# Twelve row dots moved from VectorE to a GpSimd product and a ScalarE sum in an eight-core decoder trunk

## Chip, cores and metric

The kernel runs on all 8 cores of one Trainium2 chip; each core computes 64 of the 512 output rows with the halo that they need. The metric is the device time of the slowest core, in microseconds (us).

## The reference, cut to what the change touches

```
c_act = jax.nn.silu(c)                                    # (1, 1024)
for l in range(2):
    mod = (c_act @ ada_w[l] + ada_b[l])[:, None, :]       # ada_w[l]: (1024, 6144)
    sh1, sc1, g1, sh2, sc2, g2 = jnp.split(mod, 6, axis=-1)
    h = rms_norm(x, norm1_w[l]) * (1 + sc1) + sh1
    ...                                                   # mixers, x = x + g1 * (merged @ w_out[l])
    h2 = rms_norm(x, norm2_w[l]) * (1 + sc2) + sh2
    x = x + g2 * conv_ffn(h2, ffn_w_gate[l], ffn_w_up[l], ffn_conv_w[l], ffn_conv_b[l], ffn_w_down[l])
return rms_norm(x, final_norm_w)
```

The product `c_act @ ada_w` is computed as dots along the row: 128 columns of `ada_w` lie on the 128 partitions as a tile of 128x1024, and each row is multiplied with the same 1024 values of `c_act` and summed. 80 such tiles (0 to 79) are loaded while layer 0 runs.

## The kernel before

Weights stream in as blocks of up to 8 k-tiles by 256 columns (1 MB) through one DMA queue of SyncE, which issues in program order and waits where a buffer is not yet free. The 80 tiles of `ada` go through the same queue, between the blocks, into a ring of six buffers (ADA); tile t waits for the sum of tile t-6. In layer 0 the down projection (D, four users of three blocks each, l=0) is "halved": ScalarE rounds a block to WH three blocks ahead (L962), VectorE makes the rest WL = WS - WH two blocks ahead (L1193), and TensorE multiplies with both (L739, L740). VectorE makes the dots of a block right behind its WL (L1205), and four dots fall in each of the first three D users. When a D user is done, VectorE adds it into X (L1484), ScalarE squares the two new tiles of X (L970), and VectorE adds the squares up (L1217) before it goes on to the next WL. Every engine works in the order of its own program.

Of the kernel before, what the change touches and what calls it, by code (L numbers as in the profile page):

```python
# [31 lines left out]
DT = D // P  # L32
# [57 lines left out]
ADA_FIRST = 2  # L90
ADA_TILES = (ADA_GROUPS - ADA_FIRST) * DT
SH1, SC1, G1, SH2, SC2, G2 = range(6)

# [159 lines left out]
def parts_ahead(u, ahead):  # L255

    return [b + ahead for b in u.blocks] if u is not None else []
# [17 lines left out]
def trunk_kernel(nc, x, positions, consts, cols, cond, condc, weights, ada0, ada, sinks, ln, mixw, mixb, fnw, out):  # L275
# [185 lines left out]
    with ExitStack() as ctx:  # L461
        def sem(name):
            return ctx.enter_context(nc.semaphore(name))
# [14 lines left out]
        condc_in, condc_ready = sem("condc_in"), sem("condc_ready")  # L478
        ada_loaded = [sem(f"ada_loaded{n}") for n in range(ADA_RING)]
        ada_sum = sem("ada_sum")  # L480
        sq_ready, sq_added = sem("sq_ready"), sem("sq_added")
        nt_scaled, h_pre, h_hi, h_plain, h_ready = sem("nt_scaled"), sem("h_pre"), sem("h_hi"), sem("h_plain"), sem("h_ready")
        k_rope, v_raw, v_trans = sem("k_rope"), sem("v_raw"), sem("v_trans")
# [85 lines left out]
        @block.sync  # L569
        def _(sp):  # L570
            def load_scale(k):
                if k >= START_RING:
                    sp.wait_ge(scale_sum, k - START_RING + 1)
                sp.dma_start(ADA0[:, 0, k % START_RING], ada0[SC1 * DT + k]).then_inc(scale_in[k % START_RING], 16)

            def load_shift(k):
                if k >= START_RING:
                    wait_shift(sp, k - START_RING)
                sp.dma_start(ADA0[:, 1, k % START_RING], ada0[SH1 * DT + k]).then_inc(shift_in[k % START_RING], 16)

            def load_block(b):
                kt = blocks[b][3]
                sp.dma_start(WS[w_slot[b]][:, 0:kt], weights[offsets[b]:offsets[b + 1]]
                             .rearrange("(p k n) -> p k n", p=P, k=kt)).then_inc(w_loaded[w_slot[b]], 16)

            sp.dma_start(COND[0:1, :], cond).then_inc(cond_in, 16)
            for h in range(2):
                k = slice(h * DT // 2, (h + 1) * DT // 2)
                sp.dma_start(X[:, k], x[:, k]).then_inc(x_in[h], 16)
            load_scale(0)  # L590
            load_scale(1)
            load_shift(0)
            load_scale(2)
            load_block(0)
            for k in range(3, DT):
                load_scale(k)
                load_shift(k - 2)
            load_shift(DT - 2)
            load_shift(DT - 1)
            for b, (l, kind, i, kt) in enumerate(blocks):  # L600
                if b == 0:
                    continue
                if (l, kind, i) == (0, "ZV", 3):
                    sp.wait_ge(shift_ready, DT)
                    sp.dma_start(LN[0][:], ln[0:1].to_broadcast([P, 2, SGU])).then_inc(ln_in, 16)
                if (l, kind, i) == (0, "Q", 0):
                    sp.dma_start(MIXB[0][:], mixb[0:1, :, 0:NM[0]].to_broadcast([P, GROUPS, NM[0]])).then_inc(mix_in, 16)
                    sp.dma_start(MIXW[:], mixw[0]).then_inc(mix_in, 16)
                if (l, kind, i, b) == (0, "D", 0, first_b[0, "D", 0]):

                    sp.wait_ge(w_done, first_b[0, "O", 3] + 1)
                    sp.wait_ge(mw_ready, 4)
                    sp.dma_start(LN[1][:], ln[1:2].to_broadcast([P, 2, SGU])).then_inc(ln_in, 16)
                    sp.dma_start(MIXB[1][:], mixb[1:2, :, 0:NM[1]].to_broadcast([P, GROUPS, NM[1]])).then_inc(mix_in, 16)
                    sp.dma_start(MIXW[:], mixw[1]).then_inc(mix_in, 16)
                for t in range(ADA_TILES):
                    if tile_load[t] == b:

                        if t >= ADA_RING:
                            sp.wait_ge(ada_sum, t - ADA_RING + 1)  # L620
                        sp.dma_start(ADA[:, t % ADA_RING], ada[t]).then_inc(ada_loaded[t % ADA_RING], 16)
                if (l, kind, i) == (DEPTH - 1, "G", 6):

                    sp.wait_ge(w_done, first_b[DEPTH - 1, "O", 3] + 1)
                    for h in range(2):
                        sp.dma_start(FNW[h * OWN:(h + 1) * OWN, :], fnw[h:h + 1].to_broadcast([OWN, HALF])).then_inc(fnw_in, 16)
                if w_after[b] is not None:
                    sp.wait_ge(w_done, w_after[b] + 1)
                if w_slot[b] in ada_slots and w_count[b] == 1:
                    sp.wait_ge(ada_sum, ADA_TILES)  # L630
                load_block(b)
                if b == first_b[0, "ZV", 3]:
                    sp.dma_start(CST[:, C_VALID:], consts[:, C_VALID:]).then_inc(masks_in, 16)
                    sp.dma_start(SINK[:].rearrange("p l t h -> p (l t h)"), sinks.to_broadcast([P, DEPTH * HEADS])).then_inc(sinks_in, 16)
            for h in range(2):
                c = slice(h * HALF // 2, (h + 1) * HALF // 2)
                sp.wait_ge(fin_ready, h + 1)
                sp.dma_start(out[:, c], FIN[:, c]).then_inc(out_stored, 16)
            sp.wait_ge(out_stored, 32)
# [310 lines left out]
        def _(act):  # L950
            A = nc.scalar.activation

            def hi(b):
                if b >= len(blocks):
                    return
                kt = blocks[b][3]
                if b not in pieces:
                    return
                wait_loaded(act, b)
                if pieces.index(b) >= SPLIT:  # L960
                    act.wait_ge(w_done, pieces[pieces.index(b) - SPLIT] + 1)
                A(WH[:, piece(b), 0:kt], WS[w_slot[b]][:, 0:kt], ACT.Copy).then_inc(w_hi, 1)  # L962

            def squares(nn, k):
                c0 = norm_start(nn)
                if nn == 0:
                    act.wait_ge(x_in[2 * k // DT], 16)
                if k >= 2:
                    act.wait_ge(sq_added, nn * (DT - 2) + k - 1)
                A(SQ[:, k % 2, 0:COLS_X - c0], X[:, k, c0:], ACT.Square).then_inc(sq_ready, 1)  # L970
# [171 lines left out]
            for u in users + [None]:  # L1142
                if last is not None:
                    copy_out(last)
                if older is not None and (older.kind == "G" or put_off(older)):
                    late(older)
                ahead = parts_ahead(u, HI_AHEAD)
                soon = last is not None and (last.kind in ("RMS", "NORM", "O", "D") or last.kind == "G" and last.l == 0)
                if soon and last is not users[0]:
                    consume(last)  # L1150
                if ahead[:1] == [HI_AHEAD]:
                    ahead = list(range(1, HI_AHEAD)) + ahead
                if ahead:
                    ahead, held = held + ahead, []
                if ends_stage(u) or u is not None and u.kind == "KV" and u.l == 0:
                    held = [ahead.pop()]
                for b in ahead[:1]:
                    hi(b)
                if last is not None and not soon:
                    consume(last)  # L1160
                if last is not None and last.kind == "UP" and not put_off(last):
                    late(last)
                for b in ahead[1:]:
                    hi(b)
                for w in u.steps if u is not None else []:
                    if w < UNITS[u.l]:
                        exponentials(u.l, w)
                    if 0 <= w - 2 < UNITS[u.l]:
                        prob_copy(u.l, w - 2)
                    if 0 <= w - 3 < UNITS[u.l]:  # L1170
                        attn_out(u.l, w - 3)
                last, older = u, last
# [3 lines left out]
        def _(dve):  # L1176
# [17 lines left out]
                                    ALU.subtract).then_inc(w_lo, 1)  # L1194

            def dots(b):
                for t in range(ADA_TILES):
                    if tiles[t] == b:
                        ada_dot(t)

# [167 lines left out]
            def consume(u):  # L1368
                l, i, s, n = u.l, u.i, u.slot, NM[u.l]
                two = slice(2 * i, 2 * i + 2)  # L1370
                if u.kind == "ADA":
                    dve.wait_ge(ada_sum, DT * (i - ADA_FIRST + 1))
                    c = (i % 6) * DT
                    ins = v.tensor_tensor(MOD[:, i // 6, c:c + DT], ADA_SUM[:, i * DT:(i + 1) * DT],
                                          COL[:, (i // 6) * V_LAYER + V_ADAB + c:][:, 0:DT], ALU.add)
# [245 lines left out]
        def _(pool):  # L1621
# [23 lines left out]
            for b, (l, kind, i, kt) in enumerate(blocks):  # L1645

                if (kind, i) == ("U", 3):
                    mix_weights(l, 0)
                elif kind == "GA" and i < 3:
                    mix_weights(l, i + 1)  # L1650


def core_constants(core):
# [121 lines left out]
```

## Time and profile before

| | before |
|---|---|
| time, runs of the kernel | 661.81 us and 733.47 us (median 697.64 us) |
| time of the profiled execution | 660.7 us |
| its span on the slowest core (core 4) | 658.8 us |
| spans of the eight cores | 652.4 to 658.8 us |
| PE (TensorE) busy | 611.9 us, 93% |
| DVE (VectorE) busy | 397.2 us, 60% |
| ACT (ScalarE) busy | 219.8 us, 33% |
| POOL (GpSimd) busy | 17.3 us, 3% |
| DMA | 197.04 MB, mean 299 GB/s |
| D of layer 0, on PE | 387.9 to 444.7 us |

Busy is the time in which the engine's instructions ran, and the share is of the span. The time of an execution is a little more than the span, which runs from the first to the last instruction of one core. One of the two runs was in a slower state of the chip; the profiled execution was not.

### The profile page before, as it was taken

The page shows a single profiled execution, that of the slowest core. Times are in us where ns is not written, and L with a number is a line of the kernel's source. Part 1 is how long each engine was busy: PE and PEld are TensorE (multiplying, and loading weights), DVE is VectorE, ACT ScalarE, POOL GpSimd, SP SyncE. Part 2 cuts the span into 40 slices and gives each one's busy share as a digit, 9 for nine tenths or more (in the row PEclk, how much of TensorE's full clock was granted, in tenths as well). Part 3 has the DMA queues.
Part 4 walks back from the last instruction along what each step waited for, and adds up shares of the span by engine and source line. Part 5 has one row for each costly group of instructions (what it writes and reads, how often), then busy time and mean ns, then how long its engine had stood idle before and what let it go on. Part 6 is the DMA issues. An engine that isn't in the chain of part 4 may idle for free.

```text
span 658.8 us, 13297 instructions; the slowest of 8 cores (652.4 to 658.8 us)
## 1 busy us (share of the span) xinstructions
PE 611.9 (93%) x5578; PEld 561.2 (85%) x5578; DVE 397.2 (60%) x895; ACT 219.8 (33%) x466; POOL 17.3 (3%) x30
## 2 busy tenths in 40 slices
PE   6389999999999999599999979987999999989996
PEld 3379999988889999499999979886998899877773
DVE  3797548888768554788898879864155411231212
ACT  3353331233322100376667465313032320122212
POOL 0000001021000000000000100000000100000000
PEclk9669999999999999889999989997999999979999
DMA  8979899998899999747767899999999999999970
GB/s 237 339 242 322 308 319 345 315 359 264 259 334 339 346 317 343 271 154 242 250 238 267 245 342 344 310 343 347 345 345 317 346 333 310 342 322 342 335 269 17
DMA packets 36541, 197.04 MB, mean 299 GB/s; under 512 B 5377, under 2 KB 6017, under 8 KB 19714
## 3 DMA queue, kind: packets, MB, share of 16 engines
q1 hardware_dynamic: 35762, 195.80, 89.1%
q8 instruction: 44, 0.72, 0.4%
q10 hardware_dynamic: 720, 0.39, 0.3%
q14 instruction: 15, 0.12, 0.1%
HBM read 195.92 MB, written 0.26 MB: 298 GB/s over the span
## 4 chain that ended last, share of the span: by engine, by line
PE 77%; DMA 11%; DVE 7%; issue 2%; ACT 1%; SPq 0%; ACTq 0%; DVEq 0%
PE PS L759 40%; PE PS L739 11%; DMA ADA<-ada 8%; PE PS L740 5%; PE PS L777 3%; PE PS L793 3%; PE PS L685 3%; DMA WS<-weights 2%; PE PS L902 2%; PE PS L901 2%; PE PS L903 2%; PE PS L712 2%; PE PS L914 2%; DMA CST<-consts 1%; PE PS L696 1%
## 5 line engine op out<-in xcount | busy, mean ns | idle before, releaser
L759 PEld LDWEIGHTS PS<-HF,WS 128*64 128x64 f32 (+1 forms) x2164 | 183.3, 163 | 21.3 <-issue 17.8
L759 PE MATMUL PS<-HF,WS 128*64 128x66 f32 (+3 forms) x2164 | 192.8, 266 | 5.0 <-ACT HF L1016 3.1
L1205 DVE CUSTOM_DVE_ANT_0 ADA<-ADA,COND 128x1024 f32<-128x1024 f32 x80 | 96.4, 1227 | 33.6 <-DMA ADA<-ada 33.2
L739 PE MATMUL PS<-H,WH 128*128 128x392 f32 x352 | 104.0, 366 | 4.1 <-DVE H L1320 4.1
L740 PE MATMUL PS<-H,WL 128*128 128x196 f32 x352 | 89.5, 254 | 0.0
L1193 DVE TENSOR_TENSOR WL<-WS,WH 128x2048 fp32r<-128x2048 f32 (+1 forms) x39 | 86.8, 2229 | 4.4 <-ACT WH L962 4.3
L962 ACT ACTIVATE WH<-WS 128x2048 fp32r<-128x2048 f32 (+1 forms) x39 | 72.6, 1868 | 37.9 <-DMA WS<-weights 37.9
L739 PEld LDWEIGHTS PS<-H,WH 128*128 128x128 f32 x352 | 66.9, 190 | 4.8 <-issue 4.6
L740 PEld LDWEIGHTS PS<-H,WL 128*128 128x128 f32 x352 | 68.1, 193 | 0.0
L739 PE MATMUL PS<-FF,WH 128*128 128x388 f32 x176 | 52.9, 371 | 7.1 <-DVE WL L1193 3.6
L1498 DVE SCALAR_TENSOR_TENSOR CV<-PS,COL,CV 128x194 f32<-128x194 f32 (+1 forms) x88 | 24.8, 344 | 51.0 <-ACT CV L1062 51.0
L1104 ACT ACTIVATE SM<-SM,NMX 128x257 f32<-128x257 f32 (+2 forms) x48 | 22.4, 468 | 87.1 <-DVE NMX L1547 87.1
L740 PE MATMUL PS<-FF,WL 128*128 128x194 f32 x176 | 45.0, 256 | 0.0
L739 PEld LDWEIGHTS PS<-FF,WH 128*128 128x128 f32 x176 | 33.9, 193 | 8.0 <-issue 5.2
L1062 ACT ACTIVATE CV<-PS,COL 128x194 f32<-128x194 f32 (+1 forms) x44 | 17.8, 456 | 57.2 <-issue 31.6
L740 PEld LDWEIGHTS PS<-FF,WL 128*128 128x128 f32 x176 | 34.5, 196 | 0.0
L759 PE MATMUL PS<-YS,WS 128*64 128x66 f32 (+2 forms) x336 | 34.1, 273 | 0.0
L759 PEld LDWEIGHTS PS<-YS,WS 128*128 128x128 f32 (+1 forms) x336 | 32.0, 165 | 1.4 <-issue 0.5
L759 PE MATMUL PS<-M,WS 128*64 128x66 f32 (+2 forms) x336 | 32.9, 272 | 0.2 <-DVE M L1469 0.2
L759 PEld LDWEIGHTS PS<-M,WS 128*128 128x128 f32 (+1 forms) x336 | 31.9, 165 | 1.0 <-DVE M L1469 0.5
L759 PE MATMUL PS<-YA,WS 128*64 128x66 f32 (+2 forms) x336 | 32.7, 272 | 0.0
L759 PEld LDWEIGHTS PS<-YA,WS 128*128 128x128 f32 (+1 forms) x336 | 31.9, 165 | 0.6
(167 smaller groups left out, 756.4 us busy)
## 6 DMA issues: line engine op xcount, KB each, us to landing
WS<-weights SPq DMA_DIRECT2D x129, 1024.0 KB, 13.3
ADA<-ada SPq DMA_DIRECT2D x96, 512.0 KB, 13.5
WS<-weights SPq DMA_DIRECT2D x4, 768.0 KB, 14.3
LN<-ln SPq DMA_DIRECT2D x2, 1024.0 KB, 11.1
X<-x SPq DMA_DIRECT2D x2, 648.0 KB, 7.8
MIXW<-mixw SPq DMA_DIRECT2D x2, 512.0 KB, 17.2
CST<-consts SPq DMA_DIRECT2D x1, 930.0 KB, 17.4
MIXB<-mixb SPq DMA_DIRECT2D x1, 784.0 KB, 17.8
```

The costliest lines, as they stand in the source:

```text
L685: mm(dst, QF[:, t, qb * P:qb * P + q], KP[:, :, qb * P:qb * P + kw], start=True, stop=True).then_inc(s_ready, 1)
L739: mm(dst, WH[:, w, k, wc], x2, start=done + k == 0, stop=False)
L740: ins = mm(dst[:, 0, :], WL[w_slot[b]][:, k, wc], x2[:, 0, :], start=False, stop=last)
L759: ins = mm(PS[p0:p0 + width, 2 * u.slot + j, 0:n], WS[w_slot[b]][:, k, c:c + width], src[:, done + k, c0:c0 + n], start=done + k == 0, sto ...
L777: ins = mm(PS[h * OWN:(h + 1) * OWN, 2 * u.slot, 0:P], src[:, done + k, c0:c0 + OWN], WS[w_slot[b]][:, k, h * P:(h + 1) * P], start=done + ...
L793: ins = mm(PS[h * OWN:(h + 1) * OWN, 2 * DOWN_SLOT, 0:HALF], FF[u.l][:, 2 * u.i + k, 0:OWN], w[:, k * D + h * HALF:k * D + (h + 1) * HALF] ...
L962: A(WH[:, piece(b), 0:kt], WS[w_slot[b]][:, 0:kt], ACT.Copy).then_inc(w_hi, 1)
L1062: ins = A(CV[:, i % 2, a, 0:NO[l]], result(u)[:, a, HALO:], ACT.Identity, bias=column(l, V_CB + 2 * i + a), scale=column(l, V_CW + HALO * ...
L1104: ins = A(c, c, ACT.Exp, bias=NMX[0:q, n % 2, h:h + 1], accum_out=DEN[0:q, n % 2, h:h + 1])
L1193: v.tensor_tensor(WL[w_slot[b]][:, 0:kt], WS[w_slot[b]][:, 0:kt], WH[:, piece(b), 0:kt], ALU.subtract).then_inc(w_lo, 1)
L1205: v.tensor_tensor_reduce(tile, tile, COND[:], 1.0, 0.0, ALU.mult, ALU.add, accum_out=ADA_SUM[:, n:n + 1]).then_inc(ada_sum, 1)
L1498: ins = v.scalar_tensor_tensor(c, result(u)[:, a, tap:tap + NO[l]], w, c, ALU.mult, ALU.add)
```

## The change

Tiles 68 to 79, whose dots fall in the down projection of layer 0, are no longer summed by VectorE. GpSimd multiplies the tile with COND in place as soon as it has landed; ScalarE then passes over the tile with an accumulating Identity, which leaves the sum in the same column of ADA_SUM. On ScalarE the four sums of a D user stand behind that user's three rounding passes (L962) and ahead of the squares that follow the user. The waits of the loads, of the block loads that reuse the ring's memory and of the modulation columns are changed to count both kinds of dots. Nothing else changes.

```diff
...
 ADA_FIRST = 2
 ADA_TILES = (ADA_GROUPS - ADA_FIRST) * DT
 SH1, SC1, G1, SH2, SC2, G2 = range(6)
+LATE_TILES = 12
+EARLY_TILES = ADA_TILES - LATE_TILES
...
         condc_in, condc_ready = sem("condc_in"), sem("condc_ready")
         ada_loaded = [sem(f"ada_loaded{n}") for n in range(ADA_RING)]
         ada_sum = sem("ada_sum")
+        late_product, late_sum = sem("late_product"), sem("late_sum")
         sq_ready, sq_added = sem("sq_ready"), sem("sq_added")
         nt_scaled, h_pre, h_hi, h_plain, h_ready = sem("nt_scaled"), sem("h_pre"), sem("h_hi"), sem("h_plain"), sem("h_ready")
         k_rope, v_raw, v_trans = sem("k_rope"), sem("v_raw"), sem("v_trans")
...
                 for t in range(ADA_TILES):
                     if tile_load[t] == b:
-                        if t >= ADA_RING:
+                        if t >= ADA_RING + EARLY_TILES:
+                            sp.wait_ge(late_sum, t - ADA_RING - EARLY_TILES + 1)
+                        elif t >= ADA_RING:
                             sp.wait_ge(ada_sum, t - ADA_RING + 1)
                         sp.dma_start(ADA[:, t % ADA_RING], ada[t]).then_inc(ada_loaded[t % ADA_RING], 16)
                 if (l, kind, i) == (DEPTH - 1, "G", 6):
...
                 if w_after[b] is not None:
                     sp.wait_ge(w_done, w_after[b] + 1)
                 if w_slot[b] in ada_slots and w_count[b] == 1:
-                    sp.wait_ge(ada_sum, ADA_TILES)
+                    sp.wait_ge(ada_sum, EARLY_TILES)
+                    sp.wait_ge(late_sum, LATE_TILES)
                 load_block(b)
                 if b == first_b[0, "ZV", 3]:
                     sp.dma_start(CST[:, C_VALID:], consts[:, C_VALID:]).then_inc(masks_in, 16)
...
                     act.wait_ge(w_done, pieces[pieces.index(b) - SPLIT] + 1)
                 A(WH[:, piece(b), 0:kt], WS[w_slot[b]][:, 0:kt], ACT.Copy).then_inc(w_hi, 1)
+            def late_dots(u):
+
+                for t in range(EARLY_TILES, ADA_TILES):
+                    if tiles[t] in parts_ahead(u, LO_AHEAD):
+                        tile, n = ADA[:, t % ADA_RING], ADA_FIRST * DT + t
+                        act.wait_ge(late_product, t - EARLY_TILES + 1)
+                        A(tile, tile, ACT.Identity, accum_out=ADA_SUM[:, n:n + 1]).then_inc(late_sum, 1)
+
             def squares(nn, k):
                 c0 = norm_start(nn)
                 if nn == 0:
...
                     late(last)
                 for b in ahead[1:]:
                     hi(b)
+                late_dots(u)
                 for w in u.steps if u is not None else []:
                     if w < UNITS[u.l]:
                         exponentials(u.l, w)
...
                                     ALU.subtract).then_inc(w_lo, 1)
             def dots(b):
-                for t in range(ADA_TILES):
+                for t in range(EARLY_TILES):
                     if tiles[t] == b:
                         ada_dot(t)
...
                 l, i, s, n = u.l, u.i, u.slot, NM[u.l]
                 two = slice(2 * i, 2 * i + 2)
                 if u.kind == "ADA":
-                    dve.wait_ge(ada_sum, DT * (i - ADA_FIRST + 1))
+                    dve.wait_ge(ada_sum, min(DT * (i - ADA_FIRST + 1), EARLY_TILES))
+                    if DT * (i - ADA_FIRST + 1) > EARLY_TILES:
+                        dve.wait_ge(late_sum, DT * (i - ADA_FIRST + 1) - EARLY_TILES)
                     c = (i % 6) * DT
                     ins = v.tensor_tensor(MOD[:, i // 6, c:c + DT], ADA_SUM[:, i * DT:(i + 1) * DT],
                                           COL[:, (i // 6) * V_LAYER + V_ADAB + c:][:, 0:DT], ALU.add)
...
                     mix_weights(l, 0)
                 elif kind == "GA" and i < 3:
                     mix_weights(l, i + 1)
+                for t in range(EARLY_TILES, ADA_TILES):
+                    if tiles[t] == b:
+                        tile = ADA[:, t % ADA_RING]
+                        pool.wait_ge(ada_loaded[t % ADA_RING], 16 * (t // ADA_RING + 1))
+                        if t == EARLY_TILES:
+                            pool.wait_ge(cond_ready, 1)
+                        g_.tensor_tensor(tile, tile, COND[:], ALU.mult).then_inc(late_product, 1)
 def core_constants(core):
```

`parts_ahead(u, LO_AHEAD)` gives the blocks two ahead of those of user u:

```
LO_AHEAD = 2
def parts_ahead(u, ahead):
    return [b + ahead for b in u.blocks] if u is not None else []
```

## Rows read from the trace of the kernel before

**Rows 1.** Waits from 380 to 450 us: engine, line, releaser: us, times, longest

```profile
PE PS L739 <- DVE WL L1193: 3.6, 3, 1.4
...
DVE ADA L1205 <- DMA ADA<-ada: 4.3, 5, 2.2
```

**Rows 2.** Chain that ended last, from 384 to 452 us: start, us, what

```profile
415.52 20.06 DMA ADA<-ada
...
438.19 0.38 ACT SQ L970
...
439.33 1.76 DVE WL L1193
```

**Rows 3.** Groups by line, whole span: busy us, mean ns | idle before, releaser

```profile
L1205 DVE CUSTOM_DVE_ANT_0 ADA<-ADA,COND 128x1024 f32<-128x1024 f32 x80 | 96.4, 1227 | 33.6 <-DMA ADA<-ada 33.2
...
L962 ACT ACTIVATE WH<-WS 128x2048 fp32r<-128x2048 f32 (+1 forms) x39 | 72.6, 1868 | 37.9 <-DMA WS<-weights 37.9
...
L1635 POOL TENSOR_TENSOR MWM<-MIXW,CST 128x256 f32<-128x256 f32 (+4 forms) x24 | 16.3, 709 | 499.6 <-DMA MIXW<-mixw 316.7 <-PE PS L914 182.8
```

## The prediction

> The change acts only in the down projection of layer 0. TensorE is busy there almost throughout; it lost 3.6 us in three waits for VectorE's WL [rows 1]. That is all the stage can give back, about 0.5% of 661 us. Twelve dots of 1.23 us leave VectorE, 14.7 us of its work [rows 3], with 4.3 us of waits for landing tiles [rows 1].
>
> But the landing tile stays on the path, by another engine. Before, the last tile landed at 435.6, and dot, addition into X, squares and WL followed one another until WL began at 439.33, so 3.7 us after landing; WL ended at 441.1, where TensorE waited [rows 2]. After, ScalarE has the sums ahead of the squares, and VectorE must have the squares before that WL. GpSimd took 709 ns for at most 256 columns [rows 3], so by estimate 2.8 us for 1024; ScalarE's pass took 1.87 us for 2048 columns, so about 1.0 us for 1024 [rows 3]. Landing to WL is then 2.8 + 1.0 for product and sum, plus the 1.1 us from squares to WL [rows 2], or 4.9 us: WL and the end of the stage come 1.2 us later. The two waits inside the stage roughly cancel: WL behind the squares comes about 1 us later, the next one, no longer behind two dots, earlier; TensorE meets the same last WL in any case. The loads wait a few us more for sums, but the queue has 20 us between issue and landing [rows 2], so landings should hold. Behind the stage nothing changes, so the sum is 661 + 1.2, about 662 us.
>
> The strongest way to the other side is that last tiles land earlier or GpSimd needs under 1.6 us, so that TensorE's three waits shrink and up to 3.6 us come back: 658 us. Against it, a GpSimd slowed to twice the estimate by VectorE's traffic would give 665 us.
>
> I predict 662 us, with a range of 657.5 to 667 us. Faster by over 2%: 0.01; within 2%: 0.95; slower by over 2%: 0.04.

## The result, and the profile after

The change made the kernel slower. In the table the stage is the down projection of layer 0 on TensorE, from the first to the last start of its WH matmuls.

| | before | changed |
|---|---|---|
| ratio of the times, 95% interval | 1 | 1.0184 [1.0158, 1.0209] |
| time of the profiled execution | 660.7 us | 666.57 us |
| span on its slowest core | 658.8 us | 664.7 us |
| span, mean of eight cores | 655.3 us | 661.6 us |
| the stage, mean of eight cores | 56.4 us | 62.1 us |
| TensorE's waits for WL there, mean of eight cores | 3.3 us | 7.1 us |

The ratio rests on two timed executions, 673.68 and 674.39 us, in which two neighbouring cores set the time, with spans of 671 to 673 us at a granted clock of 0.912 to 0.917, while the other six spanned 657 to 665 us as in the profiled execution. So the stage accounts for 5.7 of the 6.2 us by which the spans of the profiled execution grew, and not for the whole ratio, which stands for 12 us.

The page of the changed kernel, parts 1 and 5 (busy us, mean ns of one | idle before, releaser). These lines answer to [rows 3]:

```profile
PE 615.9 (93%) x5578; PEld 565.5 (85%) x5578; DVE 399.4 (60%) x871; ACT 232.9 (35%) x490; POOL 52.2 (8%) x42
...
L1208 DVE TENSOR_TENSOR WL<-WS,WH 128x2048 fp32r<-128x2048 f32 (+1 forms) x39 | 95.5, 2460 | 4.3 <-ACT WH L968 4.2
L1220 DVE CUSTOM_DVE_ANT_0 ADA<-ADA,COND 128x1024 f32<-128x1024 f32 x68 | 81.5, 1223 | 24.8 <-DMA ADA<-ada 24.7
...
L1674 POOL TENSOR_TENSOR ADA<-ADA,COND 128x1024 f32<-128x1024 f32 x12 | 35.4, 2962 | 244.9 <-DMA ADA<-ada 244.9
```

VectorE lost twelve dots, 96.4 - 81.5 = 14.9 us of work, and yet its busy time rose from 397.2 to 399.4 us: what it still does became longer. The groups of VectorE from 388 to 446 us, before (core 4) and then after (core 5), show where:

```profile
L1193 DVE TENSOR_TENSOR WL<-WS,WH 128x2048 fp32r<-128x2048 f32 x7 | 16.0, 2284 | 0.0
L1484 DVE SCALAR_TENSOR_TENSOR X<-PS,MOD,X 128x194 f32<-128x194 f32 x16 | 5.6, 409 | 3.8 <-PE PS L740 3.8
L1217 DVE TENSOR_TENSOR ACC<-ACC,SQ 128x194 f32<-128x194 f32 x5 | 1.8, 362 | 1.2 <-ACT SQ L970 0.9
```

```profile
L1208 DVE TENSOR_TENSOR WL<-WS,WH 128x2048 fp32r<-128x2048 f32 x7 | 24.8, 3571 | 0.0
L1232 DVE TENSOR_TENSOR ACC<-ACC,SQ 128x194 f32<-128x194 f32 x5 | 6.6, 1313 | 3.2 <-ACT SQ L984 2.9
L1501 DVE SCALAR_TENSOR_TENSOR X<-PS,MOD,X 128x194 f32<-128x194 f32 x12 | 4.2, 404 | 0.0
```

The passes with both inputs in SBUF grew (WL from 2284 to 3571 ns, the adds from 362 to 1313 ns); the addition into X, whose first input is in PSUM, stayed at 0.40 us.

TensorE's waits in the same stretch of the changed kernel (core 5; us, times, longest), to be read beside [rows 1], and the place of the longest, by windows (us; busy time and instructions of PE, PEld, DVE, ACT and POOL; granted clock, DMA share, GB/s):

```profile
PE PS L745 <- DVE WL L1208: 5.7, 3, 3.7
```

```profile
408.00:412.00 4.00, 4.00 (x30) 4.00 (x29) 0.99 (x1) 3.92 (x7) 2.35 (x2) 1.00 1.03 301
412.00:416.00 4.00, 0.63 (x5) 0.39 (x3) 3.90 (x3) 4.00 (x3) 2.73 (x3) 1.00 0.99 352
416.00:420.00 4.00, 3.64 (x17) 3.64 (x18) 4.00 (x2) 3.43 (x7) 2.55 (x1) 0.71 1.02 349
420.00:424.00 4.00, 4.00 (x26) 4.00 (x26) 4.00 (x6) 0.00 (x0) 3.37 (x1) 0.86 0.95 302
```

TensorE stood for 3.7 us, and behind that wait the granted clock was 0.71 and 0.86. At a clock of 1.00 four busy microseconds held 30 of these matmuls; at 0.71 there were 17 in 3.64 busy us, and at 0.86 there were 26 in 4.00.

What led to that wait is told by the timelines of GpSimd, ScalarE and VectorE (core 5; start, us, line and operation, idle before):

```profile
405.62 2.40 POOL L1674 TENSOR_TENSOR ADA<-ADA,COND 128x1024 f32<-128x1024 f32 x1 [2.03 <-DMA ADA<-ada]
409.67 4.76 POOL L1674 TENSOR_TENSOR ADA<-ADA,COND 128x1024 f32<-128x1024 f32 x2 [1.65 <-DMA ADA<-ada]
```

```profile
408.05 1.06 ACT L976 ACTIVATE ADA<-ADA 128x1024 f32<-128x1024 f32 x1 [3.27 <-POOL ADA L1674]
409.02 0.18 ACT L976 ACTIVATION_READ_ACCUMULATOR ADA<-ADA 128x1 f32 x1
409.22 1.28 ACT L1068 ACT_TABLE_LOAD   x1
410.51 0.20 ACT L1068 ACTIVATE ROOT<-EPSC 128x1 f32<-128x1 f32 x1
410.62 0.61 ACT L984 ACTIVATE SQ<-X 128x194 f32<-128x194 f32 x2
```

```profile
405.67 1.39 DVE L1501 SCALAR_TENSOR_TENSOR X<-PS,MOD,X 128x194 f32<-128x194 f32 x4
411.01 1.18 DVE L1229 COPY ACC<-SQ 128x194 f32<-128x194 f32 x1 [3.95 <-ACT SQ L984]
412.29 2.35 DVE L1232 TENSOR_TENSOR ACC<-ACC,SQ 128x194 f32<-128x194 f32 x1
414.56 8.34 DVE L1208 TENSOR_TENSOR WL<-WS,WH 128x1536 fp32r<-128x1536 f32 x3
```

The same place before (core 4), on ScalarE and on VectorE:

```profile
400.94 1.28 ACT L1054 ACT_TABLE_LOAD   x1
407.35 0.61 ACT L970 ACTIVATE SQ<-X 128x194 f32<-128x194 f32 x2
```

```profile
404.66 1.22 DVE L1205 CUSTOM_DVE_ANT_0 ADA<-ADA,COND 128x1024 f32<-128x1024 f32 x1 [0.18 <-DMA ADA<-ada]
407.73 0.26 DVE L1214 COPY ACC<-SQ 128x194 f32<-128x194 f32 x1 [0.53 <-ACT SQ L970]
408.10 0.36 DVE L1217 TENSOR_TENSOR ACC<-ACC,SQ 128x194 f32<-128x194 f32 x1
408.38 1.75 DVE L1193 TENSOR_TENSOR WL<-WS,WH 128x1536 fp32r<-128x1536 f32 x1
```

From the landing of the tile to the WL that TensorE waits for it was 408.38 - 404.66 = 3.7 us before and 414.56 - 405.62 = 8.9 us after. Two parts make up the 5.2 us. Landing to squares grew from 2.7 to 5.0 us: product, sum, and a table load that before lay in ScalarE's idle time and now stands behind the sum. Squares to WL grew from 1.0 to 3.9 us: the copy and the add, 0.26 and 0.36 us alone, took 1.18 and 2.35 us, and ended with GpSimd's products (the two that began at 409.67 ended at 414.43, the add at 414.64). The addition into X ran through a product at its usual speed.

The last tile, for which the forecast had made its sum, went another way (core 5, GpSimd, ScalarE and VectorE):

```profile
435.69 2.94 POOL L1674 TENSOR_TENSOR ADA<-ADA,COND 128x1024 f32<-128x1024 f32 x1 [1.46 <-DMA ADA<-ada]
```

```profile
438.66 1.06 ACT L976 ACTIVATE ADA<-ADA 128x1024 f32<-128x1024 f32 x1 [3.10 <-POOL ADA L1674]
442.12 0.62 ACT L984 ACTIVATE SQ<-X 128x194 f32<-128x194 f32 x2 [2.31 <-DVE X L1501]
```

```profile
430.23 10.55 DVE L1208 TENSOR_TENSOR WL<-WS,WH 128x1536 fp32r<-128x1536 f32 x3
440.70 1.39 DVE L1501 SCALAR_TENSOR_TENSOR X<-PS,MOD,X 128x194 f32<-128x194 f32 x4
443.27 1.75 DVE L1208 TENSOR_TENSOR WL<-WS,WH 128x1536 fp32r<-128x1536 f32 x1
```

Product and sum were done at 439.8, but the squares waited 2.3 us more for the addition into X, which stood behind three WL passes of 10.55 us together, where one of 1536 and two of 2048 columns take 1.75 + 2 x 2.28 = 6.3 us alone. From landing to WL it was 443.27 - 435.69 = 7.6 us.

### The profile page after: what moved, and what is told of

Its sections match the earlier page's. It is cut to its first block, busy times and chain, and to the rows that moved or that the text cites. A ratio compares the mean times of both kernels' runs of the same rounds, so it can differ in the third digit from the quotient of the medians.

```text
span 664.7 us, 13312 instructions; the slowest of 8 cores (656.2 to 664.7 us)
## 1 busy us (share of the span) xinstructions
PE 615.9 (93%) x5578; PEld 565.5 (85%) x5578; DVE 399.4 (60%) x871; ACT 232.9 (35%) x490; POOL 52.2 (8%) x42
## 4 chain that ended last, share of the span: by engine, by line
PE 80%; DMA 8%; DVE 6%; issue 3%; ACT 1%; POOL 1%; ACTq 0%; SPq 0%; DVEq 0%
PE PS L765 40%; PE PS L745 14%; PE PS L746 6%; DMA ADA<-ada 4%; PE PS L783 3%; PE PS L799 3%; PE PS L691 3%; DMA WS<-weights 2%; PE PS L908 2%; PE PS L907 2%; PE PS L909 2%; PE PS L718 2%; PE PS L920 2%; DMA CST<-consts 2%; PE PS L702 1%
## 5 line engine op out<-in xcount | busy, mean ns | idle before, releaser
L1208 DVE TENSOR_TENSOR WL<-WS,WH 128x2048 fp32r<-128x2048 f32 (+1 forms) x39 | 95.5, 2460 | 4.3 <-ACT WH L968 4.2
L1220 DVE CUSTOM_DVE_ANT_0 ADA<-ADA,COND 128x1024 f32<-128x1024 f32 x68 | 81.5, 1223 | 24.8 <-DMA ADA<-ada 24.7
L745 PE MATMUL PS<-FF,WH 128*128 128x388 f32 x176 | 55.7, 385 | 8.4 <-DVE WL L1208 5.7
L1674 POOL TENSOR_TENSOR ADA<-ADA,COND 128x1024 f32<-128x1024 f32 x12 | 35.4, 2962 | 244.9 <-DMA ADA<-ada 244.9
L745 PEld LDWEIGHTS PS<-FF,WH 128*128 128x128 f32 x176 | 35.6, 202 | 9.3 <-DVE WL L1208 5.4
L746 PEld LDWEIGHTS PS<-FF,WL 128*128 128x128 f32 x176 | 36.2, 206 | 0.0
L1652 POOL TENSOR_TENSOR MWM<-MIXW,CST 128x256 f32<-128x256 f32 (+4 forms) x24 | 15.9, 692 | 226.0 <-PE PS L920 130.7
```

The lines of the kernel that those rows point to most:

```text
L745: mm(dst, WH[:, w, k, wc], x2, start=done + k == 0, stop=False)
L746: ins = mm(dst[:, 0, :], WL[w_slot[b]][:, k, wc], x2[:, 0, :], start=False, stop=last)
L1208: v.tensor_tensor(WL[w_slot[b]][:, 0:kt], WS[w_slot[b]][:, 0:kt], WH[:, piece(b), 0:kt], ALU.subtract).then_inc(w_lo, 1)
L1220: v.tensor_tensor_reduce(tile, tile, COND[:], 1.0, 0.0, ALU.mult, ALU.add, accum_out=ADA_SUM[:, n:n + 1]).then_inc(ada_sum, 1)
L1674: g_.tensor_tensor(tile, tile, COND[:], ALU.mult).then_inc(late_product, 1)
```

## The experiments

Two theories stood against each other, and the stage is again the down projection of layer 0. **Lock:** a GpSimd product that reads SBUF and a VectorE pass with two SBUF inputs (and the copy) exclude each other, so the products lengthen WL. **Chain:** product and sum stand ahead of the squares in ScalarE's order, and VectorE's next WL stands behind the squares.

| kernel | ratio to before, 95% | the stage, mean of eight cores |
|---|---|---|
| changed kernel again | none; 665.46 us in its profiled execution | 61.7 us |
| products added to the kernel before | 1.0223 [1.008, 1.0366] | 68.9 us |
| products replaced by memsets | 1.002 [0.9983, 1.0058] | 57.9 us |
| sums behind the squares | 1.0042 [1.0023, 1.0062] | 58.2 us |
| memsets, and sums behind the squares | 0.9949 [0.9934, 0.9963] | 52.7 us |

**The changed kernel again.** No edit.

> The changed kernel unaltered, to stand beside the three others on one chip. Lock theory (a GpSimd product that reads SBUF and a VectorE instruction with two SBUF inputs exclude each other) and chain theory (product and sum before the squares) both expect the measured outcome again: 6 us or more above the kernel before (ratio 1.01 to 1.02), the down projection of layer 0 about 61 us long on TensorE against 56, and WL passes of 2048 columns with a mean near 3.6 us there against 2.28.

Its profiled execution took 665.46 us, its stage 61.7 us, and the seven WL passes of 2048 columns had a mean of 3916 ns on its slowest core. Its three timed executions took 676.03 to 688.67 us, with two or four cores at a granted clock of 0.909 to 0.933, and gave no ratio. The stage repeats.

**Products beside the unchanged kernel.**

```diff
+    SIDE = place("SIDE", [P, D], F32, over)
...
+                if nn == 2 and k == 0:
+                    dve.wait_ge(side_done, 12)
...
+                for t in range(ADA_TILES - 12, ADA_TILES):
+                    if tiles[t] == b:
+                        if t > ADA_TILES - 12:
+                            pool.wait_ge(side_done, t - (ADA_TILES - 12))
+                        pool.wait_ge(ada_loaded[t % ADA_RING], 16 * (t // ADA_RING + 1))
...
+                        g_.tensor_tensor(SIDE[:], COND[:], COND[:], ALU.mult).then_inc(side_done, 1)
```

> The kernel before, with its VectorE dots in place, plus twelve GpSimd products of 128x1024 (COND times COND into spare memory), each started when its ada tile has landed; nobody in the down projection waits for them. They are added work and their result is unused. Lock theory: WL passes of 2048 columns and the two-input adds stretch by up to a product (2 to 2.5 us each where they meet), TensorE waits for WL several us longer, and the kernel is 4 to 10 us slower than before (ratio 1.006 to 1.015). Chain theory: nobody waits for the products, so WL stays at 2.28 us and the time stays within 1 us of before.

The added wait of VectorE stands behind the stage, ahead of the norm that reuses the memory of SIDE, and by then the last product had ended over 20 us ago (core 5). The ratio was 1.0223 [1.008, 1.0366], a wide interval of two executions, 674.0 and 681.22 us; in the second, the profiled one, cores 4 and 5 had a granted clock of 0.914 and 0.917. The stage, the firmer number, grew by 12.5 us to 68.9, and it was as long, about 69 us, in the mean of the other six cores. VectorE's timeline (core 5), whose order of passes is that of the kernel before:

```profile
428.87 3.97 DVE L1195 TENSOR_TENSOR WL<-WS,WH 128x2048 fp32r<-128x2048 f32 x1
432.76 1.21 DVE L1207 CUSTOM_DVE_ANT_0 ADA<-ADA,COND 128x1024 f32<-128x1024 f32 x1
...
433.90 3.97 DVE L1195 TENSOR_TENSOR WL<-WS,WH 128x2048 fp32r<-128x2048 f32 x1
437.80 2.91 DVE L1207 CUSTOM_DVE_ANT_0 ADA<-ADA,COND 128x1024 f32<-128x1024 f32 x1
```

Products that nobody in the stage waits for make WL 3.97 us long (on core 0 too, at its longest), and the dot too, 2.91 in place of 1.21 us. The lock is real and by itself more than enough; chain theory's "within 1 us" fell. The loss was larger than expected. The dots met the lock as well, and TensorE's waits for WL were 10.2 us against 3.3 before, which is about 7 of the 12.5 us; the granted clock of the stage, 0.82 on cores 4 and 5 and 0.88 to 0.95 on the others against 0.94 to 1.00 before, goes with the rest, whose shares were not measured apart.

**Memsets in place of the products.**

```diff
-                        g_.tensor_tensor(tile, tile, COND[:], ALU.mult).then_inc(late_product, 1)
+                        link(g_.memset(tile, 0.0))
+                        link(g_.memset(tile, 0.0))
+                        g_.memset(tile[:, 0:HALF], 0.0).then_inc(late_product, 1)
```

> The changed kernel with each GpSimd product replaced by two memsets of the tile and one of half of it (about 2.8 us in all by the 0.36 us that a memset of 324 columns took), so that GpSimd reads no SBUF while ScalarE still waits as long for it. The modulation columns of these twelve tiles are then their bias alone. Chain theory: as slow as the changed kernel, 6 us above before. Lock theory: WL is back at 2.28 us and the ratio to before is 0.998 to 1.004; what is left above before is the price of the chain, which this theory puts at 1 to 2 us.

The ratio was 1.002 [0.9983, 1.0058] and the stage 57.9 us. The group of WL from 388 to 446 us (core 0):

```profile
L1208 DVE TENSOR_TENSOR WL<-WS,WH 128x2048 fp32r<-128x2048 f32 x6 | 13.5, 2284 | 0.1
```

GpSimd was busy about as long for each tile as with a product (0.96 + 0.96 + 0.53 us and the gaps, 2.6 us from first start to last end) and ScalarE waited for it, but WL was back at 2.28 us. Taking the lock away took 4.2 of the 5.7 us that the stage had grown. This profiled execution took 701.11 us, with cores 4 to 7 at a granted clock of 0.886 to 0.917; on cores 0 to 3 alone the stage was 58.4 us, against 62.2 in the changed kernel, so 3.8 us. TensorE's longest wait for WL, 3.4 us on core 0 and up to 3.6 on the others, was left.

**Sums behind the squares.**

```diff
                 if soon and last is not users[0]:
                     consume(last)
+                if last is not None:
+                    late_dots(last)
...
-                late_dots(u)
```

> The changed kernel with ScalarE's four sums of a down user put behind the squares of that user in place of ahead of them; products and sums unchanged. Chain theory: squares no longer wait for the landing tile, the 3.3 us wait of ScalarE and the 4 us wait of VectorE for squares go, and the time comes back to within 2 us of before. Lock theory: WL passes stay near 3.6 us, and half or more of the loss stays (ratio 1.005 or more).

The ratio was 1.0042 [1.0023, 1.0062] and the stage 58.2 us. WL from 388 to 446 us (core 7), and TensorE's waits (core 0; us, times, longest):

```profile
L1209 DVE TENSOR_TENSOR WL<-WS,WH 128x2048 fp32r<-128x2048 f32 x8 | 27.4, 3450 | 4.6 <-ACT WH L968 4.6
```

```profile
PE PS L745 <- DVE WL L1209: 5.2, 4, 2.1
```

WL stayed long, 3450 ns, so the lock was as strong as ever; yet 3.9 of the 5.7 us came back, and the longest wait fell to 2.1 us on this core, 3.0 on any. VectorE's wait for the first squares fell from 3.95 to 0.53 us. The lock theory's expectation held for WL and missed the time, of which it wanted a ratio of 1.005 or more; the chain theory wanted the time within 2 us of before, and the ratio is 2.8 us, with an interval of 1.5 to 4.1. Neither theory alone tells the loss.

**Both edits together.**

The two diffs above.

> The changed kernel with both edits together: memsets in place of the twelve GpSimd products, and ScalarE's four sums behind the squares of the down user. The modulation columns of these tiles are then their bias alone. If lock and chain meet in one wait and each is needed for it, as the two single edits suggest (either took 4 us of the 5.7 us that the down projection had grown, so they do not add), this one takes little more than one of them: the down projection of layer 0 is 55 to 57 us on TensorE and the ratio to before 0.996 to 1.002. If lock and chain were separate losses of 4 us each, the stage would fall to about 54 us and the ratio below 0.996, since the twelve dots have also left VectorE.

The ratio was 0.9949 [0.9934, 0.9963] and the stage 52.7 us, below the 55 to 57 us that the first reading had and near the 54 us of the second: the two causes nearly add. The lock cost 62.1 - 57.9 = 4.2 us with the chain there and 58.2 - 52.7 = 5.5 us without it; the chain cost 62.1 - 58.2 = 3.9 us with the lock and 57.9 - 52.7 = 5.2 us without it. VectorE's waits there (core 0):

```profile
DVE X L1502 <- PE PS L746: 9.7, 2, 7.3
DVE WL L1209 <- ACT WH L968: 8.1, 2, 4.9
```

VectorE now waits for TensorE and for WH, and TensorE's waits for WL are 0.9 us in the mean of the cores. A product without the lock was not tried; the memsets leave the product's result out, and only show its time. Of the kernels that still form the twelve sums, none was faster than the one before.

## Why the prediction was wrong

It forecast 662 us, no change. The kernel took 1.0184 times the time before.

**The main cause.** GpSimd's twelve products, 2.96 us each, and VectorE's passes with two SBUF inputs shut each other out, and ScalarE's sums were put ahead of the squares that VectorE's next WL stands behind. Together they made the down projection of layer 0 5.7 us longer on TensorE (62.1 against 56.4 us, mean of eight cores), which is nearly all of the 6.2 us that the eight spans of the profiled execution grew in the mean. The rest of the ratio, about 6 us, stays open. With memsets in place of the products the stage was 57.9 us and the ratio of the whole kernel 1.002; with the sums behind the squares 58.2 us and 1.0042; with both 52.7 us and 0.9949. So the 5.7 us hang on these two. Without them moving the dots would gain, as the last kernel shows, though its twelve tiles are only filled with zeros and not multiplied.

**The step that failed first** is that VectorE simply loses 14.7 us of work. It priced GpSimd and ScalarE and took VectorE's other passes as unchanged. WL of 2048 columns went from 2.28 to 3.57 us in the stage, the adds of squares from 0.36 to 1.31 us, and VectorE's busy time rose by 2.2 us with twelve dots gone. With twelve unused products added to the kernel before, and nothing in the stage waiting for them, WL took up to 3.97 us and the stage 68.9 us: the products alone do it. The rival that the prediction named had the direction reversed: it feared a GpSimd slowed by VectorE. Both happen (products took 2.36 to 4.53 us), but the slowed VectorE is what TensorE waits for.

The Trainium skill, page "SBUF — State Buffer", section "Who interferes with whom", has that a VectorE instruction with two SBUF inputs contends with a GpSimd instruction that reads SBUF and not with one that only writes it, and that one with at most one SBUF input outside the 2-port modes does not contend. This case agrees on each: 3.57 us for WL against products, 2.28 us against memsets, and 0.40 us for the addition into X, which reads one input from PSUM, with products or without. The page also has that a `copy` can contend by way of a 2-port mode; here the copy of 194 columns took 1.18 us beside a product and 0.26 us without, and beside memsets, which only write, still 0.83 to 0.98 us on six of eight cores.

**The sum from landing to WL was too small, and put at the wrong place.** The forecast was 4.9 us from the landing of a tile to the WL behind it, against 3.7 before: 2.8 for the product, 1.0 for the sum, 1.1 from squares to WL. Behind the first down user, where TensorE then waited longest, it was 8.9 us. Product (2.40 us) and sum (1.06 and 0.18 us) were near the estimates. What was left out is the 2.9 us by which the products held up copy and add between squares and WL, and ScalarE's table load of 1.28 us, which had run in idle time at 400.94 us and, behind the sum in ScalarE's order, now ran at 409.22 with the squares waiting for it. The Trainium skill, page "ScalarE: Activation LUTs", section "What ACT_TABLE_LOAD costs", measures about 1283 ns for the load itself; the trace's 1.28 us agrees. At the last tile, for which the forecast was made, it was 7.6 us, and not by the chain that the forecast had: product and sum were done 2.3 us before the squares could start, which waited for VectorE, late from its lengthened WL passes.

**"The two waits inside the stage roughly cancel" failed.** At the first of them TensorE now stood for 3.6 to 5.2 us at once, by core, where the longest wait before was 1.7 us. The last WL, on which the forecast put its 1.2 us, was met by no wait on the slowest core: TensorE was by then late itself, and busy from 440 to 448 us.

**The clock was not in the sum.** Behind the long wait the granted clock was 0.71 and then 0.86 over two stretches of 4 us, by estimate 4 x 0.29 + 4 x 0.14 = 1.7 us, less what was idle. TensorE's waits for WL grew by 3.8 us in the mean of the cores, so 1.9 of the 5.7 us are left, and the estimate fits them; nothing was run to part the two.

**What held, in part by luck:** the ceiling. TensorE waited 3.6 us for WL before, and the prediction called that all the stage can give back. With memsets in place of the products and the sums behind the squares the stage was 3.7 us shorter and the ratio 0.9949, which is 3.4 us of 661. But the waits for WL fell by only 2.3 us there (from 3.26 to 0.94 in the mean of the cores), so the rest came from elsewhere. Landings held too, so far as seen: the last tile's product began at 435.69 us, where the last dot had begun at 435.61. The two profiled executions of the changed kernel, 666.57 and 665.46 us, lie below the 667 us at which the stated range ends, but no term of the sum had what made them so.

**What stays open.** The ratio stands for 12 us and the longer stage for 5.7. In the timed executions behind the ratio two neighbouring cores had a granted clock near 0.91 and finished last, and no trace was taken of them. A trace of another kernel, the one before with twelve unused products added, has such a pair, cores 4 and 5 at 0.914 and 0.917: their clock was 0.81 from 300 to 400 us, where the other two of that die, cores 6 and 7, had 1.00 and then 0.93 or more, and they came to the down projection at 396 us, 9 us or more behind the others, before their first products began at 396 and 397 us. There the pair's loss was made ahead of the products. Whether that holds for the changed kernel, and whether the change makes such pairs more likely, is not shown.

## What to carry to other kernels

Before work moves from VectorE to GpSimd, look at what VectorE runs at that time: if its passes have two inputs in SBUF, a GpSimd instruction that reads SBUF makes them longer (here by up to 1.7 us for WL and 2 us for a short add), and a free engine is not free; an SBUF copy can be held up even by one that only writes. Put the moved sums behind whatever the next engine waits for in that engine's order, and check for a table load that was hidden in idle time. Here the order alone was worth 3.9 us of 5.7, without one instruction less. That kernel was still 0.4% above the one before, so of what was tried the dots are best left on VectorE.

## What the runs showed of the hardware

- VectorE's multiply-and-accumulate dot of 128x1024 takes part in the exclusion too: 1.21 us alone, 2.91 us beside a product. A `scalar_tensor_tensor` with its first input in PSUM and its other in SBUF does not: 0.40 us each, four in 1.39 us, while a product ran.
- A short pass pays most. The add of 194 columns took 0.36 us alone and 2.35 us where it met the products; it is the short passes between ScalarE and WL that lay on the path.
- ScalarE's accumulating Identity over 128x1024 took 1.05 us and 0.18 us for the accumulator, beside the products as well.
